# Six weight buffers in place of five, tokens put aside in HBM, and w1 and w3 read in runs of 32 KB

## The chip, the core and the metric

The kernel runs on one core of one Trainium2 chip, all in float32. The metric is the time of one execution on the device in microseconds (us), and the runs given are compared by their median. Inputs lie in HBM, and the output goes back to HBM.

## The reference, cut to what matters

Two layers of a hybrid backbone over 256 latent tokens and 256 context tokens of 1024 features. A layer is a mixer (gated linear attention beside neighbourhood attention, merged by gates), followed by a mixture of 16 experts, of which each token visits two. The last layer updates the latent tokens alone, so the second mixture sees 256 tokens where the first sees 512.

```python
def moe_ffn(h, w_router, b_router, w1, w3, w2):
    N, D = h.shape
    aff = jax.nn.sigmoid(h.astype(jnp.float32) @ w_router.astype(jnp.float32))
    ...
    def run_block(args):
        tok, e = args
        xb = h_pad[tok]
        return (jax.nn.silu(xb @ w1[e]) * (xb @ w3[e])) @ w2[e]
    ...
# w1, w3, w2: (DEPTH, 16, 1024, 1024) float32: 4 MiB for each matrix, 12 MiB for an expert, 192 MiB for a layer
```

## The kernel before, in words

The engines run programs of their own and meet at semaphores. SyncE (SP) issues nearly all weight loads, GpSimd (POOL) the scatter, the gather and the loads of token blocks, ScalarE (ACT) the stores of results.

**Space.** `units` is one SBUF tensor of 12 units, 16 KB per partition each. In the mixer unit 0 holds the residual tokens `xT` (turned, features on partitions), unit 1 the normed tokens `hT`, units 2 and 3 the ring of mixer weights, units 4 to 11 what the mixer computes. In the expert stage `xT` stays in unit 0, unit 1 holds the small tiles of the token block at work (`xblk`, `xbT`, `silu_g`, `hblk`, `hbT`, `yblk`), and units 2 to 11 are five buffers of 4 MiB, used as a ring.

**Expert stage.** The tokens, normed and turned back to rows in `h2n`, are scattered to HBM (`xbuf`) so that each expert's rows are together, padded to blocks of 32 rows. A layer's stage then runs over the experts 0 to 15 in order and, inside, over the blocks of the expert (`expert_block`). Each block: `gate_up` in two halves (64 products with both matrices w1 and w3, 256 columns in one instruction where the two ring places stand in rising order, L763; else 128 columns in twice as many, L767, which is so for experts 1, 6 and 11), silu and product on ScalarE and VectorE, `turn_hidden` for each half, then `down` with w2 (L774). The next block's tokens are turned on TensorE inside this block (`turn_block`), which lets POOL load the block after it (`load_x`, L1445, four DMAs of 32 KB). VectorE empties the result into `yblk` once the store of the block before has landed (`y_out`), and ScalarE stores it with four DMAs of 32 KB (L1050).

**Order of the weight loads.** Load n is matrix n % 3 of (w1, w3, w2) of expert n // 3. Loads 0 and 1 go out during the mixer, 2 and 4 after the point "merge" (the mixer's last product is done), 3 after the scatter has landed, since its place still holds `h2n` and the router's tiles. Every later load n waits until load n - 5 has been used up (L406, its waits stand in the loop over n):

```python
                for n in range(WBUF, 3 * NE):
                    e, which = (n - WBUF) // 3, (n - WBUF) % 3
                    if which != 1:
                        done = sp.value_load(blocks[0:1, 0, e:e + 1], min_val=1, max_val=MAXB)
                    if which == 0:
                        sp.wait_ge(m["gu_ps"], 2 * done)
                    elif which == 2:
                        sp.wait_ge(m["y_ps"], done + AHEAD["y_ps"])
                    load_expert(l, n)
```

So w2 of expert e+1 goes out when the gate and up products of expert e have ended, w1 of expert e+2 right behind it, and w3 of expert e+2 when expert e is done. Each load has partition p take row k * 128 + p for the 8 values of k, in pieces of 4 KB.

After the stage the results are gathered and combined into `xT`.

## Time and profile before

| | us |
|---|---|
| median of 3 runs | 2461.34 (2460.52 to 2463.8) |
| the profiled execution, its own time | 2468.28 |
| its span, first to last instruction | 2466.7 |

The profiled execution is 6.9 us above the median. Its span has two mixers (up to about 758, and from about 1385 to 1895) and two expert stages (806.9 to 1376.3 and 1933.8 to 2426.7). In the expert stages TensorE is on the path together with the weight transfers. Times in all rows are us from the start of the span.

### The profile page before, as it was taken

The page shows a single profiled execution, that of the slowest core. Times are in us where ns is not written, and L with a number is a line of the kernel's source. Part 1 is how long each engine was busy: PE and PEld are TensorE (multiplying, and loading weights), DVE is VectorE, ACT ScalarE, POOL GpSimd, SP SyncE. Part 2 cuts the span into 40 slices and gives each one's busy share as a digit, 9 for nine tenths or more (in the row PEclk, how much of TensorE's full clock was granted, in tenths as well). Part 3 has the DMA queues.
Part 4 walks back from the last instruction along what each step waited for, and adds up shares of the span by engine and source line. Part 5 has one row for each costly group of instructions (what it writes and reads, how often), then busy time and mean ns, then how long its engine had stood idle before and what let it go on. Part 6 is the DMA issues. An engine that isn't in the chain of part 4 may idle for free.

```text
span 2466.7 us, 44469 instructions
## 1 busy us (share of the span) xinstructions
PE 2006.1 (81%) x18702; PEld 1096.3 (44%) x18702; DVE 461.5 (19%) x1180; ACT 495.0 (20%) x1017; POOL 170.5 (7%) x321
## 2 busy tenths in 40 slices
PE   6999999999994889988777499999997447764454
PEld 3444445544442544454444254445686323522222
DVE  3113224421023011100000421324303000000003
ACT  2043233320002111211111114324302101110011
POOL 0100000000001111111111100000000100100001
PEclk8999999999996999999888699999999778886787
DMA  9974210132315599699999655201264899999992
GB/s 345 313 251 149 91 54 15 35 137 85 119 68 222 208 367 351 237 402 365 403 401 401 183 182 195 76 35 69 103 239 167 322 405 404 404 404 405 405 400 73
DMA packets 211916, 585.21 MB, mean 237 GB/s; under 512 B 31868, under 2 KB 40116, under 8 KB 211796
## 3 DMA queue, kind: packets, MB, share of 16 engines
q1 hardware_dynamic: 163252, 495.40, 52.8%
q10 hardware_dynamic: 32512, 49.96, 5.8%
q0 software_dynamic: 16032, 38.05, 4.4%
q8 instruction: 100, 1.64, 0.3%
q14 instruction: 20, 0.16, 0.0%
HBM read 554.80 MB, written 32.27 MB: 238 GB/s over the span
## 4 chain that ended last, share of the span: by engine, by line
PE 61%; DMA 27%; SPq 4%; DVE 3%; issue 2%; ACT 1%; POOL 1%; ACTq 0%; DVEq 0%; POOLq 0%
DMA units<-in_w 22%; PE ps L482 19%; PE ps L485 13%; PE ps L763 8%; PE ps L774 4%; SPq L406 4%; PE ps L464 3%; PE ps L767 2%; PE ps L494 2%; DMA units<-in_w_ada 2%; PE ps L524 2%; PE ps L582 2%; PE ps L541 2%; DMA units<-in_w_in 1%; PE ps L599 1%
## 5 line engine op out<-in xcount | busy, mean ns | idle before, releaser
L763 PE MATMUL ps<-units 128*32 128x256 f32 x6528 | 418.0, 414 | 211.3 <-DMA units<-in_w 206.8
L482 PE MATMUL ps<-units 128*128 128x512 f32 (+1 forms) x1408 | 476.6, 501 | 13.8 <-ACT units L926 8.2
L763 PEld LDWEIGHTS ps<-units 128*32 128x32 f32 x6528 | 218.2, 119 | 388.0 <-issue 271.6
L485 PE MATMUL ps<-units 128*128 128x512 f32 x800 | 376.7, 611 | 7.5 <-DMA units<-in_w_in 7.5
L482 PEld LDWEIGHTS ps<-units 128*128 128x128 f32 x1408 | 269.5, 192 | 218.7 <-issue 192.9
L774 PE MATMUL ps<-units 128*32 128x256 f32 x3904 | 254.6, 389 | 26.6 <-DMA units<-in_w 26.5
L464 PE MATMUL ps<-constants,units 128*128 128x128 f32 x748 | 152.7, 314 | 104.6 <-DMA units<-dispatched 46.8
L485 PEld LDWEIGHTS ps<-units 128*128 128x128 f32 x800 | 145.2, 192 | 180.7 <-issue 170.0
L464 PEld LDWEIGHTS ps<-constants,units 128*128 128x128 f32 x748 | 94.8, 153 | 228.2 <-issue 141.1
L1445 POOL DMA_DIRECT2D units<-dispatched x260 | 129.2, 498 | 965.1 <-PE ps L464 910.9
L1364 DVE TENSOR_TENSOR units<-units,ps 128x128 f32<-128x128 f32 x122 | 35.2, 288 | 730.6 <-ACT units L1041 730.6
L774 PEld LDWEIGHTS ps<-units 128*32 128x32 f32 x3904 | 116.1, 111 | 113.0 <-DMA units<-in_w 37.4
L908 ACT ACT_TABLE_LOAD x68 | 87.2, 1283 | 339.1 <-issue 322.1
L1041 ACT ACTIVATE units<-ps 128x128 f32<-128x128 f32 x122 | 32.8, 269 | 425.9 <-PE ps L763 367.6
L767 PE MATMUL ps<-units 128*32 128x128 f32 x2560 | 86.1, 290 | 38.3 <-DMA units<-in_w 29.8
L767 PEld LDWEIGHTS ps<-units 128*32 128x32 f32 x2560 | 79.1, 116 | 44.9 <-issue 42.7
L1438 POOL DMA_INDIRECT dispatched<-units,choice_slots x12 | 11.6, 963 | 1157.1 <-DVE choice_slots L1351 1154.0
L866 ACT ACTIVATE units<-ps 128x512 f32<-128x512 f32 (+1 forms) x32 | 15.7, 490 | 246.9 <-PE ps L482 246.9
L888 ACT ACTIVATE units<-ps,softmax_stats 128x512 f32<-128x512 f32 (+1 forms) x48 | 29.6, 616 | 150.5 <-DVE softmax_stats L1121 118.1
L494 PE MATMUL ps<-units,silu_c 128*32 128x128 f32 x1536 | 48.7, 282 | 7.4 <-DMA units<-in_w_ada 6.4
L1366 DVE COPY units<-ps 128x256 f32<-128x256 f32 x61 | 25.9, 425 | 150.7 <-PE ps L464 150.7
L494 PEld LDWEIGHTS ps<-units,silu_c 128*32 128x32 f32 x1536 | 42.7, 113 | 24.1 <-issue 23.9
(165 smaller groups left out, 1191.5 us busy)
## 6 DMA issues: line engine op xcount, KB each, us to landing
units<-in_w SPq DMA_DIRECT2D x96, 4096.0 KB, 31.4
units<-in_w_in SPq DMA_DIRECT2D x26, 2048.0 KB, 8.0
units<-in_w_ada ACTq DMA_DIRECT2D x20, 2048.0 KB, 10.3
units<-dispatched POOLq DMA_DIRECT2D x260, 32.0 KB, 5.1
units<-in_w_ada SPq DMA_DIRECT2D x4, 2048.0 KB, 18.2
units<-in_w_bo_gla SPq DMA_DIRECT2D x4, 2048.0 KB, 8.9
units<-in_w_out SPq DMA_DIRECT2D x4, 2048.0 KB, 8.1
expert_out<-units ACTq DMA_DIRECT2D x244, 32.0 KB, 5.2
```

Of the source, the lines that this page charges most:

```text
L406: sp.dma_start(ring_view(n), w.rearrange("(k p) n -> p k n", p=P)).then_inc(w_in_ring[l][ring_place(n)], 16)
L464: return nc.tensor.transpose(dst, src, ident[0:n, 0:n])
L482: mm = nc.tensor.matmul(ps[:, i, 0:N], w[:, k, i * P:(i + 1) * P], src[:, k, 0:N], start=(k == 0), stop=(k == kk - 1), skip_group_check=True)
L485: mm = nc.tensor.matmul(ps[:, BANK[cix, i], :], hT[:, k, i * P:(i + 1) * P], w[:, k, :], start=(k == 0), stop=(k == kk - 1), skip_group_ch ...
L494: mm = nc.tensor.matmul(dst[32 * j:32 * j + 32, :], csil[:, k, :], w[:, k, j * P:(j + 1) * P], start=(k == 0), stop=(k == KT - 1), skip_gr ...
L524: nc.tensor.matmul(ps[:, 4 + t % 2, k0:TOK], nqT[hp:hp + HD, h // 2, (2 * s + i) * P:(2 * s + i + 1) * P], nkT[hp:hp + HD, h // 2, k0:TOK] ...
L541: mm = nc.tensor.matmul(ps[hp:hp + HD, 7, (hs % 2) * 256:(hs % 2) * 256 + 256], nv[:, j, h * HD:(h + 1) * HD], PT[:, hs % 2, j, :], start= ...
L763: mm = nc.tensor.matmul(dst[:, 0:2 * P].rearrange("s (a n) -> s a n", a=2), x_, W[:, a:b + 1:b - a, c0:c0 + P], start=(k == 0), stop=(k == ...
L767: mm = nc.tensor.matmul(dst[:, P * w:P * w + P], x_, W[:, r, c0:c0 + P], start=(k == 0 and w == 0), stop=(k == KT - 1), skip_group_check=True)
L774: mm = nc.tensor.matmul(ps[32 * q:32 * q + 32, 4, 0:256], hbT[:, k % 2, k // 2, :], w[:, k, 256 * q:256 * q + 256], start=(k == 0), stop=( ...
L908: nc.scalar.activation(warm[:, j:j + 1], epst[0:1, :], function)
L1445: pool.dma_start(xblk[32 * q:32 * q + 32, :], xbuf[bass.ds(b * BLK, BLK), 256 * q:256 * q + 256]).then_inc(m["x_in"], 16)
```

## The change

Six buffers hold two whole experts: `WG[e % 2]` holds w1 and w3 of expert e (units 4 to 7 and 8 to 11), `W2[e % 2]` its w2 (units 0 and 1, and 2 and 3). Unit 0 is free because `xT` is written to a tensor in HBM (`tokens_aside`) at "merge" and read back once expert 14 is done; unit 1 is free because the block's small tiles move to a tensor of their own, `expert_block`, 6 KB per partition. The build sets a smaller scratch for DMAs (`dynamic_dma_scratch_size=4096`). w1 and w3 are read so that partition p takes rows 8p to 8p + 7, which lie together in HBM: one run of 32 KB per partition. The products then need the features in that order, so the copy of the normed tokens out of PSUM writes column q * 8 + k to place k * 128 + q. w2 is still read in pieces of 4 KB. With both matrices always side by side, the form with 128 columns (L767) is gone. `turn_block` stands right behind `turn_hidden(b, 1)`, ahead of `down(e, 6)`.

```diff
-        W = U[:].rearrange("p (b u) n -> p b (u n)", u=2)[:, 1:6, :]
-        xblk = U[:, 1, 0:256]
...
+        WG = [U[:, u:u + 4, :].rearrange("p (w a) n -> p w (a n)", w=2) for u in (4, 8)]
+        W2 = [U[:, u:u + 2, :].rearrange("p a n -> p (a n)") for u in (0, 2)]
+        E = sb("expert_block", [P, 1536])
+        xblk = E[:, 0:256]
...
+            def load_expert(l, e, which):
+
+                src, half = (w1, w3, w2)[which][l, e], e % 2
+                if which < 2:
+                    sp.dma_start(WG[half][:, which, :], src.rearrange("(p k) n -> p (k n)", k=KT)).then_inc(arrived(l, e, which)[0], 16)
+                else:
+                    sp.dma_start(W2[half].rearrange("p (k n) -> p k n", k=KT),
+                                 src.rearrange("(k p) n -> p k n", p=P)).then_inc(arrived(l, e, which)[0], 16)
...
                 sp.wait_ge(met, met_at(l, "merge"))
-                load_expert(l, 2)
-                load_expert(l, 4)
+                TQ = q_tiles(l) * P
+                sp.dma_start(xs[:, :, 0:TQ], xT[:, :, 0:TQ]).then_inc(s_xs, 16)
+                load_expert(l, 1, 2)
+                load_expert(l, 1, 0)
+                sp.wait_ge(s_xs, 16 * (l + 1))
+                sp.wait_ge(r_lg, l + 1)
+                sp.wait_ge(r_natc, QT0[l] + q_tiles(l))
+                load_expert(l, 0, 2)
                 sp.wait_ge(met, met_at(l, "route"))
                 sp.wait_ge(m["scattered"], 16 * 2 * q_tiles(l))
-                load_expert(l, 3)
-                sp.wait_ge(m["xT_ps"], 1)
...
+                load_expert(l, 1, 1)
+
+                for e in range(NE - 1):
+                    done = sp.value_load(blocks[0:1, 0, e:e + 1], min_val=1, max_val=MAXB)
+                    if e < NE - 2:
                         sp.wait_ge(m["gu_ps"], 2 * done)
-                    elif which == 2:
+                        load_expert(l, e + 2, 0)
+                        load_expert(l, e + 2, 1)
                         sp.wait_ge(m["y_ps"], done + AHEAD["y_ps"])
-                    load_expert(l, n)
+                        load_expert(l, e + 2, 2)
+                    else:
+                        sp.wait_ge(m["y_ps"], done + AHEAD["y_ps"])
+                        sp.dma_start(xT[:, :, 0:TQ], xs[:, :, 0:TQ]).then_inc(s_xr, 16)
...
                     for k in (0, 2, 4):
                         down(e, k)
                     turn_hidden(b, 1)
+                    turn_block(b + 1)
                     down(e, 6)
-                    turn_block(b + 1)
...
-                    nc.scalar.activation(h2n[:, i, :], ps[:, b:b + 2, :].rearrange("p b n -> p (b n)"), ACT.Copy).then_inc(r_natc, 1)
+                    nc.scalar.activation(h2n[:, i, :].rearrange("p (k q) -> p q k", k=KT),
+                                         ps[:, b:b + 2, :].rearrange("p b (q k) -> p (b q) k", k=KT), ACT.Copy).then_inc(r_natc, 1)
...
+                dve.wait_ge(s_xr, 16 * (l + 1))
...
-    nc = _bacc.Bacc("TRN2", target_bir_lowering=False, num_devices=1)
+    nc = _bacc.Bacc("TRN2", target_bir_lowering=False, num_devices=1, dynamic_dma_scratch_size=4096)
```

SP's program in layer 0, from the load of w3 of expert 0 on. In a row, `in_w` is any expert matrix, 128x8x1024 a load in pieces of 4 KB and 128x8192 one in runs of 32 KB; a TENSOR_LOAD fetches the block count ahead of a wait. Before:

```order
L406 DMA units<-in_w 128x8x1024
L400 DMA units<-in_w_bo_na 128x4x512
L400 DMA units<-in_w_out 128x8x512 x2
L406 DMA units<-in_w 128x8x1024 x3
L450 TENSOR_LOAD expert_blocks
L450 ISA x2
L452 REGISTER_ALU
L406 DMA units<-in_w 128x8x1024 x2
L450 TENSOR_LOAD expert_blocks
```

Of the change:

```order
L406 DMA units<-in_w 128x8192
L400 DMA units<-in_w_bo_na 128x4x512
L400 DMA units<-in_w_out 128x8x512 x2
L444 DMA tokens_aside<-units 128x4096
L408 DMA units<-in_w 128x8x1024
L406 DMA units<-in_w 128x8192
L408 DMA units<-in_w 128x8x1024
L406 DMA units<-in_w 128x8192
L456 TENSOR_LOAD expert_blocks
L456 ISA x2
L458 REGISTER_ALU
L406 DMA units<-in_w 128x8192 x2
```

The store of the tokens now stands ahead of the first of four loads, where there were three; behind the first wait on gate and up stand w1 and w3 of the expert after next, where w2 of the next expert and w1 of the one after stood.

TensorE's program for the blocks of expert 1, the loop's body from its first product to its last (L464 and, in the change, L474 are transposes). Before:

```order
L767 MATMUL ps<-units 32x128 x64
L792 REGISTER_ALU
L767 MATMUL ps<-units 32x128 x32
L780 REGISTER_ALU
L464 MATMUL ps<-constants,units 128x128
L767 MATMUL ps<-units 32x128 x32
L774 MATMUL ps<-units 32x256 x12
L780 REGISTER_ALU
L464 MATMUL ps<-constants,units 128x128
L774 MATMUL ps<-units 32x256 x4
L751 ISA
L464 MATMUL ps<-constants,units 128x128 x2
```

Of the change:

```order
L770 MATMUL ps<-units,expert_block 32x256 x32
L797 REGISTER_ALU
L770 MATMUL ps<-units,expert_block 32x256 x16
L785 REGISTER_ALU
L474 MATMUL ps<-constants,expert_block 128x128
L770 MATMUL ps<-units,expert_block 32x256 x16
L779 MATMUL ps<-units,expert_block 32x256 x12
L785 REGISTER_ALU
L474 MATMUL ps<-constants,expert_block 128x128
L761 ISA
L474 MATMUL ps<-constants,expert_block 128x128 x2
L779 MATMUL ps<-units,expert_block 32x256 x20
```

The products with 128 columns are half as many with 256, and the two transposes of the next block moved ahead of four products of `down`.

## Rows read from the trace of the kernel before

**Rows 1.** The page: DMA busy tenths in 40 slices of 61.7 us.

```profile
span 2466.7 us, 44469 instructions
DMA  9974210132315599699999655201264899999992
```

**Rows 2.** Stretches: length, busy PE, PEld, DVE, ACT, POOL; TensorE clock, DMA share, GB/s.

```profile
806.90:1153.30 346.40, 308.29 (x5412) 175.16 (x5412) 35.65 (x100) 62.27 (x150) 50.63 (x103) 0.95 0.83 316
1153.30:1350.30 197.00, 156.05 (x2608) 87.94 (x2608) 17.11 (x48) 30.40 (x72) 23.83 (x48) 0.90 1.03 402
1350.30:1376.30 26.00, 25.98 (x392) 13.53 (x392) 2.43 (x7) 3.58 (x10) 2.76 (x6) 0.89 0.33 126
1980.90:2400.60 419.70, 242.77 (x3915) 133.94 (x3916) 25.66 (x72) 46.08 (x108) 35.73 (x72) 0.79 1.03 404
```

**Rows 3.** TensorE in order of time, layer 0: start, us, instructions, idle time before.

```profile
806.91 6.76 PE L763 MATMUL ps<-units 128*32 128x256 f32 x96 [1.28 <-DVE units L1357]
819.97 5.36 PE L763 MATMUL ps<-units 128*32 128x256 f32 x96
831.63 5.36 PE L763 MATMUL ps<-units 128*32 128x256 f32 x96
843.98 5.51 PE L767 MATMUL ps<-units 128*32 128x128 f32 x192 [0.51 <-issue]
...
1153.33 7.62 PE L763 MATMUL ps<-units 128*32 128x256 f32 x96 [4.46 <-DMA units<-in_w]
...
1350.32 8.10 PE L763 MATMUL ps<-units 128*32 128x256 f32 x96 [6.27 <-DMA units<-in_w]
```

**Rows 4.** The same, layer 1.

```profile
1942.21 1.93 PE L763 MATMUL ps<-units 128*32 128x256 f32 x32
...
1980.90 6.86 PE L763 MATMUL ps<-units 128*32 128x256 f32 x96 [15.59 <-DMA units<-in_w]
...
2400.58 6.93 PE L763 MATMUL ps<-units 128*32 128x256 f32 x96 [16.99 <-DMA units<-in_w]
```

**Rows 5.** The DMA view of 760 to 778, where only expert weights flow.

```profile
DMA packets 1793, 7.29 MB, mean 405 GB/s; under 512 B 16, under 2 KB 16, under 8 KB 1792
```

**Rows 6.** The same of 18 to 34, where only 2 KB pieces flow.

```profile
DMA packets 3072, 6.19 MB, mean 387 GB/s; under 512 B 48, under 2 KB 48, under 8 KB 3072
```

**Rows 7.** The same of 112 to 116, three queues at once: packets, MB, time share.

```profile
q0 software_dynamic: 187, 0.70, 42.8%
q10 hardware_dynamic: 219, 0.45, 30.2%
q1 hardware_dynamic: 216, 0.44, 29.7%
```

**Rows 8.** A next block's transposes, its load's issue; landing of L1445, then of L1050.

```profile
982.07 0.44 PE L464 MATMUL ps<-constants,units 128*128 128x128 f32 x2
971.50 0.50 POOL L1445 DMA_DIRECT2D units<-dispatched  x1 [14.84 <-PE ps L464]
DMA to landing us min/median/max: 1.8/5.1/6.8
DMA to landing us min/median/max: 1.5/5.2/7.6
```

**Rows 9.** Ends of the mixer's side and start of the stage, layer 0, then layer 1.

```profile
758.11 92.16 SPq L406 DMA_DIRECT2D units<-in_w  x6
772.92 2.86 ACT L1032 ACTIVATE units<-ps 128x1024 f32<-128x1024 f32 x3 [0.61 <-PE ps L464]
783.32 1.02 POOL L1438 DMA_INDIRECT dispatched<-units,choice_slots  x1 [632.03 <-DVE choice_slots L1351]
797.61 2.08 POOL L1445 DMA_DIRECT2D units<-dispatched  x4 [4.44 <-DMA dispatched<-units,choice_slots]
1895.05 59.92 SPq L406 DMA_DIRECT2D units<-in_w  x6
1924.69 2.09 POOL L1445 DMA_DIRECT2D units<-dispatched  x4 [6.80 <-DMA dispatched<-units,choice_slots]
```

More of the change, by code:

```diff
@@ L39 @@
 XROWS = (MAXB + 4) * BLK
-WBUF = 5
 RPAD = 128
@@ L224, in build @@
         xbuf = nc.dram_tensor("dispatched", [XROWS, D], F32, kind="Internal").ap()
+        xs = nc.dram_tensor("tokens_aside", [P, KT, TOK], F32, kind="Internal").ap()
         ybuf = nc.dram_tensor("expert_out", [MAXB * BLK, D], F32, kind="Internal").ap()
@@ L264, in build @@
                for l in range(DEPTH)]
-        w_in_ring = [[sem(f"expert_weights_in_{l}_{r}") for r in range(WBUF)] for l in range(DEPTH)]
+        w_in_sbuf = [[sem(f"{w}_in_{l}_{r}") for w in ("w1", "w3", "w2") for r in range(2)] for l in range(DEPTH)]
+        s_xs, s_xr = sem("tokens_put_aside"), sem("tokens_back")
         AHEAD = {"h_sb": 2, "hT_ps": 2, "y_ps": 1, "y_sb": 1, "y_out": 64}
@@ L311, in used, with arrived @@
             return s_wused, sum(CHUNKS[k][1] not in KIND for k in range(cix + 1))
-        def ring_place(n):
-            return (n + 1) % WBUF
-        def ring_view(n):
-            return W[:, ring_place(n), :].rearrange("p (k n) -> p k n", k=KT)
+        def arrived(l, e, which):
+            return w_in_sbuf[l][2 * which + e % 2], 16 * (e // 2 + 1)
         def scan_order(d):
@@ L419, in _ @@
                         sp.wait_ge(met, met_at(l, "gate"))
-                        load_expert(l, CHUNKS[cix][2])
+                        load_expert(l, 0, CHUNKS[cix][2])
                     if CHUNKS[cix][1] == "nk":
@@ L756, in gate_up @@
                 def gate_up(e, half, k):
-                    a, b = ring_place(3 * e), ring_place(3 * e + 1)
                     for q in range(4):
                         c0 = k * D + 256 * q + P * half
-                        dst, x_ = ps[32 * q:32 * q + 32, 1 + half, :], xbT[:, k % 2, k // 2, :]
-                        if a < b:
-                            mm = nc.tensor.matmul(dst[:, 0:2 * P].rearrange("s (a n) -> s a n", a=2), x_, W[:, a:b + 1:b - a, c0:c0 + P],
-                                                  start=(k == 0), stop=(k == KT - 1), skip_group_check=True)
-                        else:
-                            for w, r in enumerate((a, b)):
-                                mm = nc.tensor.matmul(dst[:, P * w:P * w + P], x_, W[:, r, c0:c0 + P], start=(k == 0 and w == 0),
-                                                      stop=(k == KT - 1), skip_group_check=True)
+                        mm = nc.tensor.matmul(ps[32 * q:32 * q + 32, 1 + half, 0:2 * P].rearrange("s (w n) -> s w n", w=2),
+                                              xbT[:, k % 2, k // 2, :], WG[e % 2][:, :, c0:c0 + P],
+                                              start=(k == 0), stop=(k == KT - 1), skip_group_check=True)
                     return mm
                 def down(e, k):
-                    w = ring_view(3 * e + 2)
                     for q in range(4):
-                        mm = nc.tensor.matmul(ps[32 * q:32 * q + 32, 4, 0:256], hbT[:, k % 2, k // 2, :], w[:, k, 256 * q:256 * q + 256],
+                        c0 = k * D + 256 * q
+                        mm = nc.tensor.matmul(ps[32 * q:32 * q + 32, 4, 0:256], hbT[:, k % 2, k // 2, :], W2[e % 2][:, c0:c0 + 256],
                                               start=(k == 0), stop=(k == KT - 1), skip_group_check=True)
@@ L785, in expert_block @@
                     pe.wait_ge(m["xT_sb"], b + 1)
-                    for n in (3 * e, 3 * e + 1):
-                        pe.wait_ge(w_in_ring[l][ring_place(n)], 16 * (n // WBUF + 1))
+                    pe.wait_ge(*arrived(l, e, 0))
+                    pe.wait_ge(*arrived(l, e, 1))
                     pe.wait_ge(m["h_sb"], 2 * b + 1)
```

26 lines of the change are left out of this document (8 added, 18 removed).

## The prediction

> **What bounds the kernel now.** I read the page's slices first: the DMA engines stand at 9 tenths in slices 17 to 21 and again in 31 to 38, which are the expert stages, and are mostly idle between [rows 1]. So the weights of the experts set the pace there, and the question is where they do so alone. The stretches answer it. In layer 1, from 1980.90 to 2400.60, the DMA share is 1.03 at 404 GB/s while TensorE is busy 242.77 of 419.70 us: the stream of weights is the bound, and TensorE waits at each expert (15.59 us at expert 2, 16.99 at expert 15) [rows 2, 4]. In layer 0 the stage has two parts. From 806.90 to 1153.30 (experts 0 to 8, which have 25 blocks by the count of L763 and L767 in order of time) TensorE is busy 308.29 of 346.40 us and the DMA share is 0.83: TensorE's work and the stream both leave gaps, because each waits for the other through too few buffers. From 1153.30 to 1350.30 (experts 9 to 14, two blocks each) the stream is full, 1.03 at 402 GB/s [rows 2]. The last expert (26.00 us) runs with nothing left to load.
>
> Three numbers carry the rest. A block that waits for nothing takes 831.63 - 819.97 = 11.66 us [rows 3]. An expert's weights at the full stream take (1350.32 - 1153.33) / 6 = 32.83 us in layer 0 and (2400.58 - 1980.90) / 13 = 32.28 us in layer 1 [rows 3, 4]; that holds three loads and the small transfers of the blocks. And 405 GB/s for pure 4 KB pieces makes a load of 4.194 MB last 10.36 us [rows 5].
>
> **The change, part by part.** *The sixth buffer, layer 0, experts 0 to 8.* Now the three loads of expert e+2 need only expert e's buffers, and expert e+1 covers them: with three blocks it lasts 35 us against some 32. I count these experts as bound by TensorE: 25 x 11.66 = 291.5, plus 819.97 - 806.91 - 11.66 = 1.4 for the first, cold block, plus nine starts of an expert at 0.51 (the idle time at 843.98 [rows 3]), together 297.5 us. Before, it was 1153.33 - 806.91 = 346.4. So -48.9. Does the stream follow? From the first release (about 847) to w3 of expert 9 it has 23 loads, 23 x 10.05 = 231 us, and some 16 us of small transfers: 1094, while TensorE would come to expert 9 at 1104. It does, narrowly.
>
> *The stage starts later.* At "merge" in layer 0 (758.11) the queue now holds the tokens' 2.1 MB and two loads, together 10.5 MB or 26 us, so w2 of expert 0 flows from about 784, just as the scatter starts (783.32, landed before 797.61) [rows 9]. Two streams of 4.2 MB share the engines until about 804: +7, I take +8 with its own tail. In layer 1 the scatter of 2.1 MB meets the end of w1 and all of w2 (1895.05 to 1924.69 before): I take +5. Bounds: 0 if the scatter hardly suffers, +10.4, one whole load, if it stands behind it.
>
> *Runs of 32 KB.* The trace shows no piece of that size. Pieces of 2 KB flow at 387 GB/s and of 4 KB at 405 [rows 5, 6]; for one of 16 engines that is 84.7 and 161.8 ns a piece, so 77.1 ns for each 2 KB and 7.6 ns fixed. Extended to 32 KB: 1241 ns, 422 GB/s, 9.94 us a load, 0.42 less. The bounds: 0 (the cost is per byte after all), and 0.5 (the fixed part gone entirely, 2048 B in 77.1 ns). I take 0.45, or 0.9 for an expert with its two such loads. The Trainium skill, "DMA: Bandwidth & Descriptors", section "Where 436 GB/s comes from", puts the ceiling at 16 ports x 32 B x 850 MHz = 435 GB/s, by which a load could gain no more than 0.7 us; the trace's 402 to 405 lies under it.
>
> *Small transfers between long pieces.* From 112 to 116 three queues are at work, and in the same time 187, 219 and 216 pieces pass though the first queue's are twice as long [rows 7]: the engines take a piece from each queue in turn. A block's load is four DMAs, a store the same, and each leaves some data and then a mark of its end on every engine. Beside a stream of 4 KB pieces a load lands in 5.1 us (median; 1.8 at the least) and a store in 5.2 [rows 8]. If each of the eight turns of a load (data and mark, four times) waits for one 32 KB piece, 1.24 us, the load needs some 13 us from its first issue where now about 6.5 do, and TensorE turns the block 982.07 - 971.50 = 10.6 us after that issue [rows 8]. So a block load that falls into the 20 us of w1 and w3 is late by up to 2.7 us, and in an expert bound by TensorE that is one of its blocks. Bounds: 0 (long pieces are cut up, or the wait hides in the slack) to 2.7 for all 25 blocks, 67 us. I take 2 us for each of nine experts: +18. The stores have some 7 us more of slack (VectorE must empty a block only before the next one's `down`). Where TensorE waits for weights anyway, 6 to 17 us for an expert, it costs nothing. The Trainium skill, "DMA: Bandwidth & Descriptors", section "Queues, rings and completion order", has the rule: an engine goes round its queues and switches only between packets. By it the sum stays as it is; were a long run cut into small packets, the 18 us would fall away.
>
> *From expert 9 on, layer 0.* Expert 9 starts at 806.9 + 297.5 + 8 + 18 = 1130.4, before 1153.3: -22.9. Since TensorE lags there, the buffers are full: w1 and w3 of expert 10 (released at 1126 by expert 8's last up products) are there by 1152, expert 9 ends at 1154. Expert 11 needs three more loads, to 1184, and from there on each expert takes 32.83 - 0.9 = 31.9: expert 15 starts at 1184 + 4 x 31.9 = 1311.6, before 1350.3. **Layer 0: -38.7.** The last expert stays at 26.
>
> *Layer 1.* Expert 0's up products end at 1944.14 and expert 2 starts at 1980.90 [rows 4]: three loads of 10.36 and 5.7 of start. Now two loads are needed: -10.4 - 0.9 = -11.3, and +5 for the later start of the stage: -6.3. Then 13 experts at -0.9: -11.7. **Layer 1: -18.**
>
> *The rest costs nothing that shows.* The copy with turned columns writes with a stride; today the last three take 2.86 us and end at 775.8, while the scatter waits for the slots until 783.32 [rows 9]. Even at twice the time they are 4 us early, and only without that cover would they cost 4 us. The tokens' way back (2.1 and 1.0 MB, 5 and 3 us) lies beside expert 15's 26 us, where the DMA share is 0.33 [rows 2]; uncovered it would be those 8 us. L767 becomes half as many products: 5.51 against 5.36 us for the first half [rows 3], under 2 us in all where TensorE is the bound. Merged transposes: 0 to 0.2 us a block.
>
> **Sum.** -38.7 - 18 = -57 us, against the profiled execution's 2468.3; the median of the runs is 6.9 lower, so 2461 - 57 = **2404**.
>
> **Rivals.** (A) *Long pieces don't hold up the small ones* (chance 0.25). For it: loads issued in the stream already wait mainly at their start. Then the 18 us go, of which the stream takes back some 10 in experts 9 to 15: 2385 to 2398. (B) *The rate stays at 405* (0.13): 19 experts at the stream's pace lose 0.9 each, 17 us: 2421. Against it are the two rates of [rows 5, 6]. (C) *Small transfers become the bound of every block in experts 0 to 8* (0.14): stores take 12 turns, 15 us and more, and the next store waits for them. Then blocks and not weights set all of layer 0: 39 blocks x 11.66 + 1.4 + 16 x 0.51 + 8 = 472 us, plus 39 times the delay, where before it was 1376.3 - 806.9 = 569. At 2 us a block that is 550, and the kernel takes about 2461 - 19 - 17 = 2425. It ends on the **slower** side from 2.9 us a block on, a block of 14.6 us, where layer 0 has lost what layer 1 gains; at 4 us, 628, it takes some 2461 + 59 - 15 = 2505. I give 0.06 of the 0.14 to that. (D) *Runs of 32 KB are read slower*, since 128 runs lie 32 KB apart (0.05): w1 and w3 at 11.9 us a load would use up the gain; nothing in the trace speaks for it. The forecast, all terms as sized, has 0.43.
>
> **How the numbers follow.** A measurement of this kernel can tell about 0.2%, 5 us. The range reaches to (A) with no delay at the start, 2376, and to (C) and (B) together, 2442; what lies outside is the slower part of (C) and (D), and gains beyond (A), together 2 in 10. The forecast alone would hold within 2392 to 2416. Faster: 0.43 + 0.25 + 0.12 + most of (C) = 0.87; within 5 us 0.04; slower 0.09.
>
> **What the profile would show.** Expert 9's first product at about 1130 and expert 15's at 1312 in layer 0, with no wait for w2 in experts 3 to 8; expert 2 of layer 1 at 1975 and 31.4 us between experts; GB/s near 415 where it was 404; the queue of SP with 128 pieces a load where it had 1024; landing of L1445 above 8 us. Wrong would make it: TensorE idle behind `dispatched` or VectorE's copies inside an expert, a stream under 400 GB/s, or a scatter that lands over 15 us late.

## The result, and the profile after

The changed kernel takes 2480.42 us (median of 4 runs, 2479.64 to 2486.53) beside 2461.19 us (2460.52 to 2463.8) for the kernel before on the same chip: 1.0082 times as long, 95% interval 1.0064 to 1.0099. It is **slower by 0.8%**, 19 us, where I had forecast 2404 us. The profiled execution has a span of 2478.3 us, 11.6 above that of before, which itself lay 6.9 us over its median.

The page of the kernel after, its slices of 62 us:

```profile
span 2478.3 us, 41831 instructions
DMA  9974110031318488687999565301164899999992
GB/s 340 319 244 170 69 68 18 22 147 68 138 49 330 184 342 337 269 354 307 411 404 405 199 162 204 136 34 35 68 243 148 326 416 409 410 413 415 415 414 102
```

In layer 1 (slices 32 to 38) the stream runs at 409 to 416 GB/s, as the forecast had it. In layer 0 the slices 14 to 18 (counted from 0) read 8, 8, 6, 8, 7 where before they read 9, 9, 6, 9, 9 [rows 1]: the DMA engines have gaps there that they did not have.

Stretches of the kernel after: experts 0 to 8 and 9 to 14 of layer 0, experts 2 to 14 of layer 1 (columns as in [rows 2]):

```profile
815.80:1177.60 361.80, 308.51 (x4900) 168.13 (x4900) 35.49 (x100) 60.46 (x148) 50.48 (x102) 0.93 0.76 300
1177.60:1372.30 194.70, 154.34 (x2352) 82.03 (x2352) 17.09 (x49) 29.73 (x72) 23.87 (x49) 0.92 0.99 400
2003.80:2413.30 409.50, 240.74 (x3528) 123.26 (x3528) 25.65 (x72) 46.96 (x110) 35.79 (x72) 0.79 1.01 414
```

Layer 1 gained: 409.5 us where it was 419.7 [rows 2]. The loss is in experts 0 to 8: 361.8 us where 346.4 were needed before and 315.5 forecast, at a DMA share of only 0.76. What TensorE and VectorE waited for in the stage of layer 0 (total us, times, longest):

```profile
DVE expert_block L1374 <- DMA expert_out<-expert_block: 80.6, 13, 6.9
PE ps L474 <- DMA expert_block<-dispatched: 57.8, 14, 9.6
PE ps L474 <- DVE expert_block L1369: 28.5, 13, 3.0
```

No row of `in_w` is among them: with six buffers TensorE never waits for weights in this layer. It waits for the block's tokens (14 times, 57.8 us) instead, and VectorE for the landing of the store of the block before (13 times, 80.6 us), part of which it hands on: TensorE waits 28.5 us for VectorE's products (L1369), which come behind that copy. TensorE in order of time shows where:

```profile
828.76 5.36 PE L770 MATMUL ps<-units,expert_block 128*32 128x256 f32 x96
...
840.13 5.36 PE L770 MATMUL ps<-units,expert_block 128*32 128x256 f32 x96
...
849.32 2.37 PE L779 MATMUL ps<-units,expert_block 128*32 128x256 f32 x40
852.21 5.39 PE L770 MATMUL ps<-units,expert_block 128*32 128x256 f32 x96 [0.52 <-issue]
...
865.72 0.69 PE L474 MATMUL ps<-constants,expert_block 128*128 128x128 f32 x2 [4.45 <-DMA expert_block<-dispatched]
866.34 4.28 PE L779 MATMUL ps<-units,expert_block 128*32 128x256 f32 x40
870.44 5.35 PE L770 MATMUL ps<-units,expert_block 128*32 128x256 f32 x96
```

An undisturbed block takes 840.13 - 828.76 = 11.37 us. The block that opens expert 1 takes 870.44 - 852.21 = 18.23: 4.45 us stand before the next block's transposes, and the 40 products with w2 behind them take 4.28 us where the same 40 took 2.37. The reason is TensorE's clock, as the stretch of those products shows (third column from the end), after the 4.4 idle us:

```profile
853.00:861.20 8.20, 8.20 (x146) 4.57 (x136) 0.58 (x2) 2.20 (x5) 0.00 (x0) 1.00 1.07 440
861.30:865.70 4.40, 0.00 (x0) 0.00 (x0) 0.00 (x0) 0.28 (x1) 0.00 (x0) 0.74 0.90 384
866.34:870.40 4.06, 4.06 (x41) 1.95 (x44) 0.42 (x1) 0.00 (x0) 1.99 (x4) 0.52 0.85 358
870.44:875.80 5.36, 5.36 (x100) 2.76 (x92) 0.42 (x1) 1.17 (x1) 0.00 (x0) 1.00 1.02 371
```

The granted clock was 1.00 (2.4 GHz) before the wait, and 0.52, nearly all at 1.2 GHz, behind it. So this wait cost TensorE some 2 us more than its length; behind the others for tokens, 3.1 to 9.6 us long, the same 40 products took 3.6 to 4.5 us, so 1.2 to 2.1 us more.

Who is late? SyncE's issues of w1 and w3, the first of the four loads of a block's tokens, the four stores, then VectorE's wait for the stores, same place:

```profile
847.68 0.82 SPq L406 DMA_DIRECT2D units<-in_w  x2
850.05 0.50 POOL L1451 DMA_DIRECT2D expert_block<-dispatched  x1 [9.02 <-PE ps L474]
852.45 1.82 ACTq L1055 DMA_DIRECT2D expert_out<-expert_block  x4
871.93 0.42 DVE L1374 COPY expert_block<-ps 128x256 f32<-128x256 f32 x1 [5.06 <-DMA expert_out<-expert_block]
```

The tokens' load went out at 850.05, 2.4 us behind w1 and w3 in runs of 32 KB, and landed at 865.7, 15.7 us later. The store of 852.45 held VectorE until 871.9. Over the whole run one of the four loads of a block (L1451), and one of the four stores (L1055), landed after its own issue in (us, min/median/max):

```profile
DMA to landing us min/median/max: 1.8/5.8/13.8
DMA to landing us min/median/max: 1.5/6.5/19.1
```

The medians moved little, from 5.1 and 5.2; the slowest went from 6.8 to 13.8 and from 7.6 to 19.1 [rows 8].

Last, the starts of the stages, from the scatter's first issue to the first block's load and (for layer 0 and 1) TensorE's first product:

```profile
777.48 1.02 POOL L1444 DMA_INDIRECT dispatched<-units,choice_slots  x1 [622.12 <-DVE choice_slots L1356]
801.17 2.08 POOL L1451 DMA_DIRECT2D expert_block<-dispatched  x4 [13.83 <-DMA dispatched<-units,choice_slots]
815.76 6.99 PE L770 MATMUL ps<-units,expert_block 128*32 128x256 f32 x96 [1.28 <-DVE expert_block L1362]
...
1933.87 0.98 POOL L1444 DMA_INDIRECT dispatched<-units,choice_slots  x1 [523.34 <-DVE choice_slots L1356]
1969.44 7.00 PE L770 MATMUL ps<-units,expert_block 128*32 128x256 f32 x96 [1.19 <-DVE expert_block L1362]
```

From scatter to first product 38.3 us in layer 0 and 35.6 in layer 1; before it was 806.91 - 783.32 = 23.6 [rows 3, 9], and 20.7 in layer 1:

```profile
1913.13 0.98 POOL L1438 DMA_INDIRECT dispatched<-units,choice_slots  x1 [521.98 <-DVE choice_slots L1351]
1933.84 8.18 PE L763 MATMUL ps<-units 128*32 128x256 f32 x96 [1.19 <-DVE units L1357]
```

**Where the 11.6 us of the two spans went**, each term read as a difference of two starts: mixer of layer 0 up to the scatter -5.8 (the profiled execution of before was late here), start of the stage +14.7, experts 0 to 8 +15.4, experts 9 to 14 -2.3, last expert and mixer of layer 1 -1.3, start of the stage +14.9, its experts 0 and 1 -12.7, experts 2 to 14 -10.2, the end -1.1.

### The profile page after: what moved, and what is told of

Its sections match the earlier page's. It is cut to its first block, busy times and chain, and to the rows that moved or that the text cites. A ratio compares the mean times of both kernels' runs of the same rounds, so it can differ in the third digit from the quotient of the medians.

```text
span 2478.3 us, 41831 instructions
## 1 busy us (share of the span) xinstructions
PE 1991.7 (80%) x17422; PEld 1065.9 (43%) x17422; DVE 461.2 (19%) x1180; ACT 498.3 (20%) x1017; POOL 171.2 (7%) x321
## 4 chain that ended last, share of the span: by engine, by line
PE 57%; DMA 29%; DVE 4%; issue 3%; SPq 2%; ACTq 2%; ACT 2%; POOL 1%; DVEq 0%; POOLq 0%
PE ps L492 18%; PE ps L495 13%; DMA expert_out<-expert_block 10%; DMA units<-in_w 10%; PE ps L770 7%; PE ps L779 5%; PE ps L474 3%; DMA expert_block<-dispatched 3%; DMA units<-in_w_ada 2%; SPq L406 2%; PE ps L504 2%; ACTq L1055 2%; PE ps L534 2%; PE ps L592 2%; PE ps L551 2%
## 5 line engine op out<-in xcount | busy, mean ns | idle before, releaser
L770 PE MATMUL ps<-units,expert_block 128*32 128x256 f32 x7808 | 474.6, 398 | 145.8 <-DMA units<-in_w 134.9
L770 PEld LDWEIGHTS ps<-units,expert_block 128*32 128x32 f32 x7808 | 252.6, 115 | 342.0 <-issue 192.1
L492 PEld LDWEIGHTS ps<-units 128*128 128x128 f32 x1408 | 268.3, 191 | 216.8 <-issue 190.5
L779 PE MATMUL ps<-units,expert_block 128*32 128x256 f32 x3904 | 273.4, 427 | 16.7 <-DMA units<-in_w 16.7
L474 PE MATMUL ps<-constants,expert_block 128*128 128x128 f32 x248 | 62.5, 324 | 187.7 <-DMA expert_block<-dispatched 152.9
L1451 POOL DMA_DIRECT2D expert_block<-dispatched x260 | 129.4, 499 | 980.1 <-PE ps L474 917.9
L779 PEld LDWEIGHTS ps<-units,expert_block 128*32 128x32 f32 x3904 | 131.5, 122 | 129.0 <-issue 49.1
L1369 DVE TENSOR_TENSOR expert_block<-expert_block,ps 128x128 f32<-128x128 f32 x122 | 35.1, 288 | 581.3 <-ACT expert_block L1046 581.3
L474 PEld LDWEIGHTS ps<-constants,expert_block 128*128 128x128 f32 x248 | 29.9, 148 | 243.6 <-DMA expert_block<-dispatched 156.8
L474 PE MATMUL ps<-constants,units 128*128 128x128 f32 x500 | 82.9, 307 | 56.3 <-DVE units L1383 34.9
L474 PEld LDWEIGHTS ps<-constants,units 128*128 128x128 f32 x500 | 63.6, 156 | 104.1 <-issue 74.8
L1046 ACT ACTIVATE expert_block<-ps 128x128 f32<-128x128 f32 x122 | 32.5, 266 | 320.2 <-PE ps L770 320.2
L1444 POOL DMA_INDIRECT dispatched<-units,choice_slots x12 | 11.6, 964 | 1148.5 <-DVE choice_slots L1356 1145.5
L870 ACT ACTIVATE units<-ps 128x512 f32<-128x512 f32 (+1 forms) x32 | 15.7, 490 | 246.9 <-PE ps L492 246.9
L1374 DVE COPY expert_block<-ps 128x256 f32<-128x256 f32 x61 | 25.9, 424 | 204.1 <-DMA expert_out<-expert_block 103.8
L1371 DVE COPY expert_block<-ps 128x256 f32<-128x256 f32 x61 | 25.9, 424 | 179.4 <-PE ps L474 179.4
## 6 DMA issues: line engine op xcount, KB each, us to landing
units<-in_w_ada ACTq DMA_DIRECT2D x20, 2048.0 KB, 10.2
```

The source lines that it names most:

```text
L474: return nc.tensor.transpose(dst, src, ident[0:n, 0:n])
L492: mm = nc.tensor.matmul(ps[:, i, 0:N], w[:, k, i * P:(i + 1) * P], src[:, k, 0:N], start=(k == 0), stop=(k == kk - 1), skip_group_check=True)
L770: mm = nc.tensor.matmul(ps[32 * q:32 * q + 32, 1 + half, 0:2 * P].rearrange("s (w n) -> s w n", w=2), xbT[:, k % 2, k // 2, :], WG[e % 2][ ...
L779: mm = nc.tensor.matmul(ps[32 * q:32 * q + 32, 4, 0:256], hbT[:, k % 2, k // 2, :], W2[e % 2][:, c0:c0 + 256], start=(k == 0), stop=(k == ...
L1451: pool.dma_start(xblk[32 * q:32 * q + 32, :], xbuf[bass.ds(b * BLK, BLK), 256 * q:256 * q + 256]).then_inc(m["x_in"], 16)
```

## The experiments

All are timed beside the kernel before on the same chip; ratios are to that. Theories: **T1**, a small transfer waits for one long piece at each of its turns at the engines; **T2**, the new order of loads and the sixth buffer crowd the small transfers; **T3**, the smaller scratch for DMAs slows them. The columns of the tables are read from TensorE's first products: "experts 0-8" from expert 0's to expert 9's in layer 0, "9-14" from expert 9's to expert 15's, and "starts" from the scatter's first issue to the first product in layers 0 and 1.

**1. The piece size, with and without the sixth buffer.** The load of w1 and w3 in pieces of 4 KB (with the plain copy of before), 8 KB and 16 KB, and the kernel before with 32 KB runs:

```diff
# e1: 4 KB. e2 (8 KB) reads "(a p r) n -> p a (r n)" with r=2, e3 (16 KB) with r=4
-                    sp.dma_start(WG[half][:, which, :], src.rearrange("(p k) n -> p (k n)", k=KT))
+                    sp.dma_start(WG[half][:, which, :].rearrange("p (k n) -> p k n", k=KT),
+                                 src.rearrange("(k p) n -> p k n", p=P))
# e4: the kernel before, w1 and w3 by "(p k) n -> p (k n)", the copy of h2n as in the change
```

> The changed kernel, but w1 and w3 are read in pieces of 4 KB as before the change (and the copy of the normed tokens is plain again). T1 (a small transfer waits at each of its turns for one long piece): block loads and stores land in about 5 us again, TensorE does not wait for dispatched or for VectorE inside an expert of layer 0, layer 0's stage takes about 525 us where the change took 579.5 and before 569, the starts of the stages are late by some 10 us in all, and the kernel takes 2405 to 2425. T2 (the sixth buffer's order of loads crowds the small transfers, whatever the pieces are): the delays stay and the kernel takes 2475 to 2500. T3 (the smaller scratch for DMAs slows POOL's transfers): as T2.

> The changed kernel with w1 and w3 in runs of 8 KB (two rows together, the copy's order of columns to match, in four instructions). T1: a turn waits 0.31 us, the delays hide in the slack, the stream runs at about 412 GB/s in place of 404: 2400 to 2415. T2 and T3: 2470 to 2500.

> The changed kernel with w1 and w3 in runs of 16 KB (four rows together). T1: a turn waits 0.61 us; a block load needs 3.7 + 8 x 0.65 = 9 us against 10.6 of slack, a store some 12: both just fit, so little is lost inside the experts; the starts of the stages are late by some 15 us in all; 2400 to 2425. T2 and T3: 2470 to 2500.

> The kernel before, five buffers and its order of loads, but w1 and w3 in runs of 32 KB (and the copy's order of columns to match). T1: block loads and stores are late here too, by some 7 us for an expert in layer 0: the stage grows from 569 us to 600 or more, layer 1 gains 10 us by the rate: 2475 to 2510. T2: the order is that of before, so only the rate shows: 2435 to 2450.

| kernel | us, median | ratio, 95% | experts 0-8 | 9-14 | starts |
|---|---|---|---|---|---|
| after (six, 32 KB) | 2480.42 | 1.0064 to 1.0099 | 361.8 | 194.7 | 38.3, 35.6 |
| e1 six, 4 KB | 2418.83 | 0.9819 to 0.9856 | 303.2 | 197.2 | 33.9, 24.5 |
| e2 six, 8 KB | 2410.92 | 0.9785 to 0.9818 | 300.5 | 194.9 | 35.0, 28.1 |
| e3 six, 16 KB | 2419.65 | 0.9804 to 0.9859 | 310.2 | 190.9 | 36.6, 29.5 |
| e4 five, 32 KB | 2485.03 | 1.0071 to 1.0115 | 375.2 | 194.6 | 29.0, 24.4 |

The 32 KB piece alone makes either kernel slow: e4 has neither the sixth buffer nor the new order nor the smaller scratch and loses 25 us to its base, and e1 has all three and gains 41. T2 and T3 fall as causes of the loss. In layer 0 of e4 TensorE waits 51.0 us for tokens, 14 times; there the stores are hardly late (8.6 us of VectorE, 3 times). In the 8 KB version TensorE is again bound by its own work and the weights:

```profile
813.00:1113.50 300.50, 288.63 (x4900) 162.44 (x4900) 35.65 (x100) 62.05 (x150) 50.65 (x103) 0.99 0.89 349
1113.50:1308.40 194.90, 151.01 (x2355) 80.57 (x2355) 17.10 (x48) 30.42 (x72) 23.83 (x48) 0.89 1.02 406
1933.20:2345.20 412.00, 237.03 (x3528) 122.63 (x3528) 25.67 (x72) 46.11 (x108) 35.73 (x72) 0.79 1.02 410
```

The same 4900 products of experts 0 to 8 take 288.63 busy us at a clock of 0.99 here and 308.51 at 0.93 in the changed kernel: 20 of the 61 us between them are the clock, the other 41 the waits. The last row shows that 8 KB pieces have most of the rate already: 410 GB/s against 414, where before it was 404.

**2. Fewer turns.** In the changed kernel, still with 32 KB pieces: a block's tokens by one transfer (e5), only one of the four stores of results (e6), both (e7), and the twin of e7 with 8 KB pieces (e13).

```diff
# e5 (the turned tile's order of columns and the counts waited for follow)
-                    for q in range(4):
-                        pool.dma_start(xblk[32 * q:32 * q + 32, :], xbuf[bass.ds(b * BLK, BLK), 256 * q:256 * q + 256])
+                    src = xbuf.rearrange("s (q n) -> (s q) n", q=4)
+                    pool.dma_start(xblk, src[bass.ds(b * (4 * BLK), 4 * BLK), :])
...
# e6, at the store of yblk (the counts waited for follow)
-                    for q in range(4):
+                    for q in range(1):
```

> The changed kernel with its 32 KB pieces, but a block's tokens are read by one transfer instead of four on the same queue, the same 64 KB. If a small transfer waits for one long piece at each of its turns at the engines, fewer turns mean less delay: the loads of a block, whose slowest took 13.8 us, should land within about 6 us, the waits of the first product for expert_block inside the expert stage of layer 0 (9 of 14 us, and 57.8 us of the first product in all) should mostly go, and the time should fall by 15 to 40 us of the 60 that shorter pieces gave, to about 2445 to 2465 us. If instead the long pieces cost time by holding back bytes in general, whatever the number of transfers, the time stays within 5 us of 2480 us. If the stores of results are the whole of the delay, it stays there too, and the next run tells.

> The changed kernel with its 32 KB pieces, but only the first of the four stores of each block's results is issued: three quarters of the experts' results are left out, 48 KB of writes a block (some 4 MB in all, 10 us of traffic at 400 GB/s if the engines were the bound everywhere, which they are only in layer 1). If the stores delay as the loads do, the waits of VectorE for expert_out (80.6 us in 13 waits of the line of the copy, in layer 0) go to nearly nothing, and the time falls by 10 to 35 us, to about 2445 to 2470 us. If the loads alone delay, the waits of the first product take the place of VectorE's and the time falls by no more than the bytes left out, under 10 us.

> Both edits of the two runs before it together, with 32 KB pieces; three quarters of the experts' results are left out here too. If turns of small transfers behind long pieces are the whole loss of the expert stage of layer 0, this stage falls from 575 us to about 520 to 530 us, as with short pieces, and the time to about 2415 to 2430 us. If something else in the 32 KB pieces costs the time, for instance the weights themselves arriving later, the stage stays above 550 us and the time above 2445 us.

> The twin with 8 KB pieces of the run that had 32 KB pieces, one transfer for a block's tokens and a quarter of its results stored (2376 us, 499.8 us in the stage of layer 0): three quarters of the results are left out here too, so the bytes left out are the same in both. With four transfers each way the long pieces cost 69 us against 8 KB (2480 against 2411). If turns are the cause, few turns take nearly all of that away, and the twin comes to 2365 to 2385 us, within 12 us of the 32 KB one. If long pieces cost time in another way, the twin is faster by 35 us or more: 2340 us or less.

| kernel | us, median | ratio, 95% | experts 0-8 | stage of layer 0 |
|---|---|---|---|---|
| after | 2480.42 | 1.0064 to 1.0099 | 361.8 | 575.0 |
| e5 one load | 2472.01 | 1.0032 to 1.0073 | 371.3 | 588.0 |
| e6 one store of four | 2448.60 | 0.9928 to 0.9969 | 349.2 | 552.7 |
| e7 both, 32 KB | 2376.25 | 0.9642 to 0.9694 | 294.0 | 499.8 |
| e13 both, 8 KB | 2380.80 | 0.9665 to 0.9698 | 294.0 | 503.1 |

("Stage of layer 0" runs from the first product to the last gate and up product. e6, e7 and e13 leave out three of the four stores, 96 KB of a block's 128; the 64 KB in the expectation of e5 and the 48 KB in that of e6 are half of what is moved. The results left out change the second layer's routing to 24 blocks from 22, so these three are to be compared with each other and in layer 0.) e5 fell short of its 15 us, and in the stage of layer 0 it lost 13: the waits changed hands, and what it gained lies in the stage starts and in layer 1. In the stage of layer 0 of e5 the tokens are no longer late, the store is, and TensorE waits for VectorE behind it:

```profile
DVE expert_block L1374 <- DMA expert_out<-expert_block: 135.9, 14, 10.2
PE ps L474 <- DVE expert_block L1369: 103.6, 14, 7.8
```

and in e6, where the stores are not:

```profile
PE ps L474 <- DMA expert_block<-dispatched: 56.9, 14, 10.6
```

Load and store are late at the same places, so taking away one leaves the other. e5 also gives the price of a turn, since it moves the same bytes. By the packet records of layer 1 the 128 KB of a block's tokens took 9.8 us in the median from the first packet's start to the last one's end in the changed kernel, where an engine has eight turns for them (four times data and mark), and 3.6 us in e5, where it has three (48 packets on 16 engines). Both are 1.2 us a turn, and one piece of 32 KB takes 1.22.

With both edits (e7) neither transfer is in the list, and only weights are waited for; the block that opens an expert takes 855.72 - 844.27 = 11.45 us, not 18.23:

```profile
844.27 5.42 PE L770 MATMUL ps<-units,expert_block 128*32 128x256 f32 x96 [0.51 <-issue]
849.62 0.33 PE L474 MATMUL ps<-constants,expert_block 128*128 128x128 f32 x1
...
853.06 0.55 PE L474 MATMUL ps<-constants,expert_block 128*128 128x128 f32 x3
853.54 2.37 PE L779 MATMUL ps<-units,expert_block 128*32 128x256 f32 x40
855.72 5.36 PE L770 MATMUL ps<-units,expert_block 128*32 128x256 f32 x96
```

e7 came out 39 us below the least that was expected of it, and e13 shows that this is not the piece size: e7 and e13 differ in that alone. With four transfers each way that size costs 69.5 us (2480.4 against 2410.9); with few turns it costs nothing (2376.3 against 2380.8, and experts 0 to 8 take 294.0 us in both). So of the 104 us between the changed kernel and e7 some 30 come with 8 KB pieces too (e2 against e13), and 74 belong to the long pieces. That bears out T1: long pieces hurt through the small transfers beside them, for the loads shown to be by the number of turns, at equal bytes. For the stores it is not separated, as e6, e7 and e13 also leave out bytes, and the run that was to separate it has another fault (part 3).

**3. One store with all its bytes.** e11 is e5 with the results stored by a single transfer, e12 the same with 8 KB pieces and the late w2 of part 4.

```diff
-                    for q in range(4):
-                        act.dma_start(ybuf[bass.ds(b * BLK, BLK), 256 * q:256 * q + 256], yblk[32 * q:32 * q + 32, :])
+                    act.dma_start(ybuf[bass.ds(b * BLK, BLK), :].rearrange("s (q n) -> q s n", q=4), yblk)
```

> The changed kernel with its 32 KB pieces, one transfer for a block's tokens and one for its results, all results stored (128 KB a block each way). It takes the left-out bytes out of the run that stored a quarter and came to 2376 us, with a stage of 499.8 us in layer 0. If the number of turns is what counts, the stage stays near that, 500 to 515 us, the first product and VectorE have no wait longer than 3 us for expert_block or expert_out inside it, and the time is 2376 us plus up to 12 us for the 4 MB a layer that were left out, mostly in layer 1, where the engines are busy throughout: 2380 to 2400 us. If the bytes left out made that run fast, the stage goes back to 550 us or more and the time to 2440 us or more.

> Everything that helped together: six buffers, pieces of 8 KB, one transfer for a block's tokens and one for its results, the first expert's second-product weight loaded after the scatter. Late w2 gave about 11 us against the version with 8 KB pieces alone, the single token transfer about 18; one store transfer spares three issues of ScalarE and turns, worth 0 to 10 us more. By the theory of turns the gains of pieces and transfers overlap: 2370 to 2385 us. If the gains were independent and the store gave as much as the load, 2360 to 2370; if the two gains of the starts are one and the same, 2385 to 2395 us.

Both missed widely: e11 2509.72 us (1.0197 to 1.0231), the slowest of all, e12 2433.43 us (0.9874 to 0.9912), 51 us above e14, which differs from it only in the four stores. The page's queue of the stores (packets, MB, share of time), in e12:

```profile
q10 hardware_dynamic: 28852, 49.94, 5.8%
```

and in the kernel after:

```profile
q10 hardware_dynamic: 32512, 49.96, 5.8%
```

3660 fewer packets over 61 blocks are 60 a block. Four transfers leave 4 x 16 marks; this one leaves 4. I read it as put on 4 of the 16 engines, each of which moves 32 of the block's 128 pieces of 1 KB. The Trainium skill, "DMA: Bandwidth & Descriptors", section "Why a DMA increments its semaphore by 16 and not by 1", states that a transfer goes to as many engines, at most 16, as divide the slowest dimension of both its patterns; here these dimensions are 4 in HBM and 128 in the tile, and the four marks agree. So an engine has 33 turns for a store where it had 12, and VectorE waits in 13 places of layer 0 for 160.6 us in e11. That e11 failed is thus no evidence against T1. In e12 the store's packets took 11.1 us in the median in layer 1 for these 33 turns, 0.34 us each beside pieces of 0.31 us (medians of the packet records), so one piece a turn again. In e11 they took 14.8 us, 0.45 us a turn beside pieces of 1.22 us, less than one long piece each. Why stays open.

**4. The stage starts.** The 8 KB version with w2 of expert 0 loaded behind the scatter (e8), with one transfer for tokens (e9), with both (e14):

```diff
-                load_expert(l, 0, 2)
                 sp.wait_ge(met, met_at(l, "route"))
                 sp.wait_ge(m["scattered"], 16 * 2 * q_tiles(l))
+                load_expert(l, 0, 2)
                 load_expert(l, 1, 1)
```

> The version with pieces of 8 KB, but the second-product weight of the first expert is loaded after the scatter has landed, not before it. If the stage starts late because this weight's 8 MB load runs beside the scatter and the first tokens, the scatter should land 5 to 9 us sooner after its issue, the first gate/up product of both layers should start 5 to 9 us earlier, and the time should fall by 8 to 16 us in all, to about 2395 to 2403 us, unless the weight then comes too late for the first expert's second product, which would show as a wait for w2 in_w and leave the time at 2411 us or above. If the late start has another cause, the starts and the time stay within 3 us of the 8 KB version.

> The version with pieces of 8 KB, but a block's tokens are read by one transfer instead of four. With pieces this short the loads already land in 5.4 us in the median and 7.5 us at most, and the first product has no wait for them inside the stages; so by the theory of turns the gain is small, 0 to 8 us (the two stage starts, each of which waits for a first block), to about 2403 to 2411 us. A transfer that must be cut in smaller packets would instead land later and cost time; that would show in the landing of this load.

> 8 KB pieces, six buffers, one transfer for a block's tokens, the four stores as they were, and the first expert's second-product weight loaded after the scatter. Late w2 gave 11 us against 8 KB alone, the single token transfer 18 us (2411 to 2392). If both gains hold beside each other, 2378 to 2384 us; if the single token transfer already took what the late load gives at the stage starts, 2388 to 2393 us. The version with a single store came to 2433 us; if that store alone did the harm, by its four marks a block in place of 64 (the packets on its queue fell by 60 a block), this one has none of it.

| kernel | us, median | ratio, 95% | experts 0-8 | 9-14 | starts |
|---|---|---|---|---|---|
| e8 late w2 | 2399.67 | 0.9731 to 0.9793 | 300.2 | 194.6 | 24.8, 22.8 |
| e9 one load | 2392.44 | 0.9704 to 0.9743 | 297.1 | 190.4 | 32.2, 24.7 |
| e14 both | **2381.92** | 0.967 to 0.9702 | 297.9 | 190.5 | 23.2, 22.4 |

In e8 the start of layer 0 fell from 35.0 to 24.8 us (w2 is 4.2 MB, not the 8 MB of the expectation):

```profile
775.94 1.02 POOL L1447 DMA_INDIRECT dispatched<-units,choice_slots  x1 [620.85 <-DVE choice_slots L1359]
800.71 7.00 PE L771 MATMUL ps<-units,expert_block 128*32 128x256 f32 x96 [1.28 <-DVE expert_block L1365]
```

So the load beside the scatter cost 10.2 us in layer 0 and 5.3 in layer 1; the kernel gained 11.3 of these 15.5. e9 gave 18 us, beyond the 0 to 8 expected: it has 80 packets fewer per block on the tokens' queue, and in experts 2 to 14 of layer 1 the stream runs at 416 GB/s where it had 410, at the same DMA share of 1.02, which is 6 of the 18 us. In e14 the page shows

```profile
span 2380.4 us, 41288 instructions
DMA  9984210132324699799998855111364999999992
GB/s 347 306 289 160 88 36 36 36 141 72 141 71 168 247 415 416 311 416 416 416 417 340 220 179 208 40 37 70 121 232 153 390 417 416 417 416 416 416 416 90
```

416 GB/s in both layers, where the changed kernel had 409 to 416 in layer 1 with pieces four times as long. The fewer packets make that good, not the shorter pieces: e5, with 32 KB pieces and the same single load, ran at 423 (experts 2 to 14 of layer 1).

```profile
2000.00:2400.45 400.45, 239.94 (x3528) 135.08 (x3529) 25.65 (x73) 47.57 (x110) 9.66 (x18) 0.80 1.01 423
```

e14 is the fastest version that stores everything: 3.1% below the kernel before (2459.72 on its chip).

**5. The merged transposes.** The 8 KB version with `turn_block` behind `down(e, 6)` again.

```diff
                     turn_hidden(b, 1)
+                    down(e, 6)
                     turn_block(b + 1)
-                    down(e, 6)
```

> The version with pieces of 8 KB, but the transposes of the next block stand again behind the seventh second product instead of beside the turning of the intermediate: the merge of neighbouring transposes undone, the rest kept. Undisturbed blocks took 11.66 us before and 11.37 us after, with 39 and 24 or so blocks a layer of which those that wait for weights hide it. If the merge is what gave the 0.29 us, the time rises by 5 to 12 us, to about 2416 to 2423 us; if the block's time came from elsewhere, it stays within 3 us.

2413.85 us (0.9800 to 0.9833), 2.9 above e2, with intervals that overlap. Experts 0 to 8 took 304.2 us for 300.5, an undisturbed block 833.03 - 821.26 = 11.77 for 837.65 - 826.19 = 11.46:

```profile
821.26 5.36 PE L771 MATMUL ps<-units,expert_block 128*32 128x256 f32 x96
833.03 5.36 PE L771 MATMUL ps<-units,expert_block 128*32 128x256 f32 x96
```

The merge gives some 0.3 us in an undisturbed block. The 2.9 us in all are not clear of the noise, and less than the 5 to 12 expected; in layer 1 and in experts 9 to 14 TensorE waits for weights, which hides the gain.

## Why the prediction was wrong, step by step

**The step that failed is "small transfers between long pieces"**, put at +18 us and measured at 61 (361.8 us for experts 0 to 8, against 300.5 with 8 KB pieces in e2). I had its mechanism, turns behind pieces of 1.24 us (measured in the packet records: 1.218 in the median), and the waits are just behind the issues of w1 and w3. The size was wrong, for three reasons that the rows show. I charged 2 us for a token load in each of nine experts; TensorE waited 35.0 us for tokens in eight of them, up to 9.6. I excused the stores by "some 7 us more of slack"; they have 12 turns and not 8, landed up to 19.1 us after issue, and held VectorE in 13 blocks, so that the second block of an expert was late as well. And I left out that a wait lowers TensorE's clock: 20 of 61 us. The rows before had shown it, 7.62 us for the 96 products behind a wait of 4.46, where others took 5.36 [rows 3]. Experts 0 to 8 took 361.8 us, not 315.5: 46 us of the miss. Without long pieces (e2) they take 300.5 us, and I had said 297.5. That this is so near is partly luck: a block was 0.2 to 0.3 us shorter than I reckoned, and TensorE waited for weights where I had it wait for none, 4.6 us ahead of expert 9 and 2.9 before.

**Experts 9 to 14**: 194.7 us, not 181.2. I let TensorE's lag fill the buffers, so that experts 9 and 10 would run ahead of the weights in 53.6 us; they took 65.2 (1177.61 to 1242.82), and the four behind them 32.4 us each for 31.9. The buffers were full indeed, as TensorE has no wait for weights there, but its waits for tokens go on (22.8 us, 6 times). Another 13 us. What these waits cost there is not shown by a run: e2 has none of them and took 194.9 us too, since it comes to expert 9 without a lag and waits for weights instead.

**"The stage starts later"** was put at +8 and +5 and measured +14.7 and +14.9. w2 beside the scatter costs 10.2 us in layer 0 (e8), my upper bound of 10.4 where I took 8, and the first tokens and the scatter also stand beside 32 KB pieces: between the changed kernel and e2 lie 3.3 and 7.5 us. In layer 0 the 14.7 are 10.2 for w2, 3.3 for the piece size and 1.2 that e8 still has over before; in layer 1 the 14.9 are 5.3, 7.5 and 2.1. 17 us of the miss. 46 + 13 + 17 make the 76 us between forecast and result. The other terms cancel: what the mixers and the end of the changed kernel took less, 8.2 us, is about what the profiled execution of before had over its median.

**Right were** the rate of long pieces (414 GB/s in layer 1 for 404 before; 13 experts at 31.5 us, forecast 31.4), the start of layer 1's stream (-12.7 for -11.3), the gain of the sixth buffer once nothing else stands in the way, and that the copy, the detour of the tokens and the last expert cost nothing that shows. The merge gained 0.3 us a block where I gave 0 to 0.2. Of the slices, 14 and 15 are full too and 31 stands at 8 tenths [rows 1]; no term rests on that reading.

**The rivals.** (C) came nearest, on its slower side: small transfers set the pace of layer 0, and not the weights. I had named its place, cause and turning point, 2.9 us a block; the stage lasted 579.5 us to its last product with w2 (815.8 to 1395.3), by the sum of the rival (464 without the 8 of the start) 3.0 us for each of 39 blocks, and the later starts put the rest on top. But it had a delay in every block, and that is not what happened. In experts 1 to 8 the first block took 16.2 to 23.5 us, the second 13.0 to 16.7 in all but one expert, and the other blocks ran undisturbed. That the mean comes out at the rival's turning point is luck. I gave that side 0.06 because I took the median landing and the stores' slack as cover. (A), no delay, is refuted by the landings of 13.8 and 19.1 us and by e2, (B), the rate staying at 405, by the 414, and (D), 32 KB runs read slower, by the same row. The Trainium skill's rule that an engine goes round its queues and switches only between packets ("DMA: Bandwidth & Descriptors", "Queues, rings and completion order") spoke for (C) all along, and the trace agrees: 9.8 us in layer 1 for the eight turns of a block's load. I used it to keep the 18 us, and left what 12 turns of a store would make to the rival.

## What to carry to other kernels

A long piece is paid for by the others: before lengthening the pieces of a bulk stream, count the turns (data and marks, per engine) of each small transfer that must land meanwhile, multiply by a long piece's time, and compare the worst case, not the median, with the slack of that transfer in each direction. The product was right here for the loads (8 x 1.2 us) and too high for e11's store. Pieces of 8 KB had most of the gain in rate, 410 GB/s between 404 and 414, and beside them one load in place of four gave 18 us more. In the one store merged here, an outermost dimension of 4 went with 4 marks and 51 us lost (e12 against e14); and here a bulk load was better issued behind the scatter that the path waits for (11 us, e8).

## What was not expected of the hardware

- The stream's rate hangs on the packets beside it as much as on its own pieces: in layer 1 it is 410 GB/s with 8 KB pieces and 414 with 32 KB when a block's tokens take 128 packets (e2, after), and 416 and 423 when they take 48 (e14, e5).
- A turn of a small load cost one piece of the stream: 9.8 us for eight turns and 3.6 for three with the same 128 KB, beside pieces of 1.22 us.
- TensorE's granted clock was 0.52 right behind a wait of 4.45 us and 1.00 again in the next block, so the wait cost nearly half as much again (1.9 us).
- Relieving one of two transfers that are late together gave 8 or 32 us, relieving both 104. Bytes left out have a share in the 32 and the 104 that can't be told apart; with 8 KB pieces the same two edits gave 30 (e2 and e13).
